# Where the operands of the three-pass products begin in SBUF: moved from 64 bytes past a multiple of 128 to multiples of 128

## The chip, the cores and the metric

The kernel runs on one core of one Trainium2 chip. The metric is the device time of one execution in microseconds; the time of a kernel is the median of several runs.

## What is computed

The reference is two stacked blocks on 256 tokens of 1024 features in float32. The first block has two layers, and each layer is a gated FFN (1024 to 2816 and back), a mixer (an SSD scan and a dilated attention side by side, both fed by one projection of the normalised rows, both joined by an output projection) and a second gated FFN. The second block, called the third part of the kernel below, is one layer: a hybrid mixer (a convolution and a gated linear attention) and a routed mixture of 32 experts of which each token uses two.

```python
def swiglu(x, w_gate, w_up, w_down):
    return (jax.nn.silu(x @ w_gate) * (x @ w_up)) @ w_down
...
    for i in range(DEPTH):
        x = x + 0.5 * swiglu(rms_norm(x, ffn1_norm[i]), ffn1_w_gate[i], ffn1_w_up[i], ffn1_w_down[i])
        h = rms_norm(x, mix_norm[i])
        proj = h @ w_in[i]
...
        x = x + jnp.concatenate([y_ssd, y_att], axis=-1) @ w_out[i]
        x = x + 0.5 * swiglu(rms_norm(x, ffn2_norm[i]), ffn2_w_gate[i], ffn2_w_up[i], ffn2_w_down[i])
```

## The kernel before, in words

**Three passes.** Every large product is made from float32 operands that are split into a high part (rounded to fp32r) and a low part (the rest, rounded to fp32r). `three` (line 818) issues three matmuls into the same PSUM bank: high weights by low rows (line 820), low weights by high rows (line 821), high weights by high rows (line 822). So one product of a 128x128 tile by 256 columns is three weight loads and three matmuls of 256 columns. ScalarE makes the high parts (lines 1919 and 2002 for weights), VectorE the low parts (lines 2566 and 2691), SyncE's queue loads the float32 weights into the four slots of `ring` and of `ring_d`.

**Order.** Each engine has its own program, and semaphores join them. TensorE goes through the four FFNs and the two mixers (`ffn`, `ssd_and_projections`, `attention_and_out`), then through the third part (`cols_split`, `toks_split` and others) and through the experts (`gathered_experts`). In an FFN, `gate_up` (line 943) makes one tile of 128 hidden features: 2 x 8 triples of matmuls of 256 columns, with weights as the stationary operand and the normalised rows `xh`, `xl` as the moving one. `down_turned` (line 962) then makes 8 triples of 256 columns with the hidden tile `hidh`, `hidl` as the moving operand. The last FFN uses `down` (line 982) instead: 4 triples of 512 columns, where the hidden tile is stationary and the weights move. There are 22 such tiles to an FFN. In a mixer, the first eight blocks of the projection move the rows; `project` (line 1086) has the rows stationary and moves the weights, 16 blocks of 16 triples. The output projection (`out_row`, line 1252) moves the mixed rows: their high parts lie where the rows lay, their low parts in `high_b` from `Y_LOW` on. In the third part `u2h`, `u2l` move in `cols_split` and are stationary in `toks_split`. The experts (lines 1548 to 1603) have two passes of 512 columns: `ue` is stationary at lines 1560 and 1562, the hidden tile `he` at lines 1586 and 1587, and the weights move.

In the rows below, a matmul's first input is the moving operand and its second the stationary one: `misc<-xhl,high_b` moves the rows over weights.

**Places.** All tensors lie in one row of bytes per partition, and the code computes their places. Counted from the first tensor, `xhl` (the rows of FFNs and mixers, line 229) begins at byte 127,680, which is 997 x 128 + 64; `hidhl` (the hidden tile, line 227) at 119,488, which is 933 x 128 + 64. `u2_rows` begins at 53,248 and `high_b` at 61,952, both multiples of 128, and the slots of the weights' high and low parts too. `in_z`, one of the homes of the output projection's high weights (`out_high`), begins at 94,912, which is 741 x 128 + 64. Into these tensors the code puts a shift, counted in floats: `SHIFT_X` for the rows of each FFN and mixer (numbered 0 to 5), `SHIFT_HID` for the hidden tile of each FFN, `SHIFT_U2` for `u2h` and `u2l`, `Y_LOW` for the low parts of the mixed rows. With the values before, the rows, the hidden tiles, `u2h`, `u2l` and the low mixed rows all begin 64 bytes past a multiple of 128. Each tensor has 128 floats of slack for the shift (`LINES`). Every tile inside them is 256 floats or 512 floats from the next, so that all tiles of one operand keep its remainder.

Of the kernel before, what the change touches and what calls it, by code (L numbers as in the profile page):

```python
# [18 lines left out]
KD = D // P  # L19
# [19 lines left out]
SLOT_D = D  # L39
LOAD = 16  # L40
LINES = 128
SHIFT_X = {0: 0, 1: 32, 2: 0, 3: 0, 4: 32, 5: 0}
SHIFT_HID = {0: 0, 1: 0, 2: 0, 3: 0}
SHIFT_U2 = 48
Y_LOW = 48

C_FFN1, C_MIX, C_FFN2, C_CW, C_CB, C_SSD, C_QN, C_KN = 0, 8, 16, 24, 88, 104, 112, 113
N_COLA = 114
# [90 lines left out]
def two_blocks(nc, d, out):  # L139
# [33 lines left out]
    with ctx:  # L173
# [16 lines left out]
        with nc.sbuf_tensor("pad_v2", [P, rings + A_V2], F32), nc.sbuf_tensor("in_v2", [P, KD, SEQ], F32R) as in_v2, \  # L190
                nc.sbuf_tensor("in_pc", [P, KD, SEQ], F32R) as in_pc, \
                nc.sbuf_tensor("in_rT", [P, KD, SEQ], F32R) as in_rT, \
                nc.sbuf_tensor("pad_osq", [P, A_OSQ - A_RT - KD * SEQ + SHIFT_U2], F32), \
                nc.sbuf_tensor("u2l", [P, KD, SEQ], F32R) as u2l:
# [6 lines left out]
        def beside(to):  # L201

            if to > low_at[0]:
                sb(f"pad{to}", [P, to - low_at[0]])
            low_at[0] = to

        def over(name, shape):
            low_at[0] += int(np.prod(shape))
            return sb(name, [P] + shape, F32R)
# [13 lines left out]
        def halves_of(a, first, k):  # L223
            n = k * SEQ
            return [a[:, first + i * n:first + (i + 1) * n].rearrange("p (k s) -> p k s", k=k) for i in range(2)]

        hidhl = over("hidhl", [2 * 2 * SEQ + LINES])
        beside(A_X)
        xhl = over("xhl", [2 * KD * SEQ + LINES])

        hid_at = {f: halves_of(hidhl, SHIFT_HID[f], 2) for f in SHIFT_HID}
        hidh, hidl = halves_of(hidhl, 0, 2)
        rows_at = {u: halves_of(xhl, SHIFT_X[u], KD) for u in SHIFT_X}
        xh, xl = halves_of(xhl, 0, KD)
        beside(ARENA)
        x = sb("x", [P, NT, D])
        x_rows = x[:, :, :]
# [119 lines left out]
        modt = arena[:, 0:2 * P]  # L357
        u2h = u2_rows[:, SHIFT_U2:SHIFT_U2 + KD * SEQ].rearrange("p (a b) -> p a b", a=KD)
        osq = q2k2
# [200 lines left out]
        def bank_of(m):  # L560
            return misc[:, m % 4, :]
# [111 lines left out]
        def y_low_of(k):  # L673

            first_ = Y_LOW + (1 - k // KD) * SLOT + k % KD * SEQ
            return high_b[:, :, :].rearrange("p a b -> p (a b)")[:, first_:first_ + SEQ]
# [1786 lines left out]
        def _(dve):  # L2463
# [434 lines left out]
            def attention(l):  # L2898
                m0 = FILL["att", l]

                def values_low(q):
                    dve.wait_ge(y_high, 7 * l + 3 + q + 1)
                    m = m0 + AF["Y", q]
                    first_ = Y_LOW + 2 * q * SEQ
                    dve.tensor_tensor(high_b[:, :, :].rearrange("p a b -> p (a b)")[:, first_:first_ + 2 * SEQ], bank_of(m),
# [656 lines left out]
```

## Time and profile before

| | |
|---|---|
| median of three runs | 2075.02 us (2074.14 to 2082.01) |
| profiled execution, first to last instruction | 2074.6 us |
| instructions | 37,951, of them 14,911 matmuls |
| TensorE matmuls busy | 2039.4 us, 98% |
| VectorE busy | 1695.1 us, 82% |
| ScalarE busy | 1223.3 us, 59% |
| GpSimd busy | 481.8 us, 23% |
| from HBM | 481.31 MB, mean 233 GB/s |

TensorE is busy throughout; a matmul's record is longer than the time until the next one begins, because matmuls overlap in the array. So the pace of TensorE is read from the starts of neighbouring matmuls, not from their durations.

### The profile page before, as it was taken

How to read it: one execution, taken by the hardware profiler on the slowest of the kernel's cores; microseconds unless marked ns; L12 is line 12 of the kernel's file. 1: busy time of each engine (PE TensorE's matmuls, PEld its weight loads, DVE VectorE, ACT ScalarE, POOL GpSimd, SP SyncE). 2: the span in 40 equal slices, each digit the busy share in tenths (PEclk: the TensorE clock that was granted, in tenths of full speed). 3: DMA queues.
4: the chain of work that ended last, by engine and by line, in shares of the span. 5: the costliest groups of instructions: out<-in, count | busy, mean ns of one | idle time of the engine just before them, and what ended most of it. 6: DMA issues, size and time to landing. Idle time of an engine off the chain costs nothing. (4 is left out here: it accounts for less than half of the span.)

```text
span 2074.6 us, 37951 instructions
## 1 busy us (share of the span) xinstructions
PE 2039.4 (98%) x14911; PEld 1891.6 (91%) x14911; DVE 1695.1 (82%) x2106; ACT 1223.3 (59%) x1535; POOL 481.8 (23%) x254
## 2 busy tenths in 40 slices
PE   9999999999999999999999999999999999999997
PEld 9999999999999999999999999999877777777775
DVE  6787868668677887868667767998799999999998
ACT  5335565654334444565654336444478888888886
POOL 4994000007941992000008920000000000000000
PEclk9999999999999999999999999999999999999999
DMA  9775554257765774544257754445669999999994
GB/s 267 270 253 182 164 162 148 97 170 236 253 225 184 257 258 161 177 151 160 82 173 244 262 173 146 129 142 177 240 262 370 370 375 367 372 367 369 368 373 189
DMA packets 239229, 483.74 MB, mean 233 GB/s; under 512 B 10644, under 2 KB 179008, under 8 KB 222752
## 3 DMA queue, kind: packets, MB, share of 16 engines
q1 hardware_dynamic: 227168, 444.11, 61.1%
q0 software_dynamic: 11360, 37.21, 5.4%
q8 instruction: 65, 1.06, 0.2%
q10 hardware_dynamic: 608, 1.12, 0.2%
q14 instruction: 28, 0.23, 0.0%
HBM read 481.31 MB, written 1.09 MB: 233 GB/s over the span
## 5 line engine op out<-in xcount | busy, mean ns | idle before, releaser
L821 PE MATMUL misc<-xhl,ring_low 128*128 128x256 f32 x1568 | 437.3, 279 | 0.0
L820 PE MATMUL misc<-xhl,high_b 128*128 128x256 f32 x1376 | 384.9, 280 | 0.0
L822 PE MATMUL misc<-xhl,high_b 128*128 128x256 f32 x1376 | 383.7, 279 | 0.0
L821 PEld LDWEIGHTS misc<-xhl,ring_low 128*128 128x128 f32 x1568 | 294.7, 188 | 0.8
L3305 DVE TENSOR_TENSOR ring_low<-ring,high_b 128x2048 fp32r<-128x2048 f32 x128 | 287.0, 2283 | 0.6 <-issue 0.6
L2566 DVE TENSOR_TENSOR ring_low<-ring,high_b 128x2048 fp32r<-128x2048 f32 x92 | 252.2, 2780 | 12.6 <-ACT high_b L1919 12.3
L820 PEld LDWEIGHTS misc<-xhl,high_b 128*128 128x128 f32 x1376 | 259.5, 189 | 0.9
L822 PEld LDWEIGHTS misc<-xhl,high_b 128*128 128x128 f32 x1376 | 260.0, 189 | 0.0
L2279 ACT ACTIVATE high_b<-ring 128x2048 fp32r<-128x2048 f32 x124 | 235.7, 1914 | 34.1 <-DMA ring<-in_w_dram 33.3
L1807 POOL TENSOR_SCALAR arena<-arena,cact 128x1024 f32<-128x1024 f32 x56 | 223.3, 3987 | 5.7 <-DMA arena<-in_w_ada_dram 2.4
L1951 ACT ACTIVATE misc<-arena 128x256 f32<-128x256 f32 x66 | 25.7, 389 | 309.4 <-DVE arena L2618 309.4
L1560 PE MATMUL misc<-high_b,u_rows 128*128 128x512 f32 x512 | 204.0, 399 | 1.9 <-DVE u_rows L3348 1.2
L1562 PE MATMUL misc<-ring_low,u_rows 128*128 128x512 f32 x512 | 199.8, 390 | 0.0
L1919 ACT ACTIVATE high_b<-ring 128x2048 fp32r<-128x2048 f32 x92 | 170.9, 1902 | 5.9 <-DMA ring<-in_ffn_w_up_dram 5.9
L1804 POOL TENSOR_SCALAR arena<-arena,cact 128x1024 f32<-128x1024 f32 x4 | 15.9, 3975 | 615.6 <-DVE hidhl L2593 607.7
L820 PE MATMUL acc<-hidhl,high_r 128*128 128x256 f32 x528 | 148.5, 281 | 0.9 <-DVE ring_d_low L2572 0.7
L3311 DVE TENSOR_TENSOR ring_d_low<-ring_d,high_r 128x1024 fp32r<-128x1024 f32 x128 | 147.9, 1214 | 0.5
L822 PE MATMUL acc<-hidhl,high_r 128*128 128x256 f32 x528 | 147.6, 280 | 0.0
L821 PE MATMUL acc<-hidhl,ring_d_low 128*128 128x256 f32 x528 | 147.6, 280 | 0.0
L820 PE MATMUL misc<-ring_low,xhl 128*128 128x256 f32 x512 | 145.8, 285 | 1.3 <-DVE arena L2792 1.3
L2284 ACT ACTIVATE high_r<-ring_d 128x1024 fp32r<-128x1024 f32 x128 | 129.3, 1051 | 9.6 <-DMA ring_d<-in_w_dram 8.5
L1560 PEld LDWEIGHTS misc<-high_b,u_rows 128*128 128x128 f32 x512 | 96.0, 188 | 35.7 <-DVE ring_low L3305 11.0
(494 smaller groups left out, 5559.1 us busy)
## 6 DMA issues: line engine op xcount, KB each, us to landing
ring<-in_w_dram SPq DMA_DIRECT2D x128, 1024.0 KB, 7.7
ring<-in_w_in_dram SPq DMA_DIRECT2D x72, 1024.0 KB, 5.4
ring_d<-in_w_dram SPq DMA_DIRECT2D x128, 512.0 KB, 4.9
ring<-in_ffn_w_gate_dram SPq DMA_DIRECT2D x44, 1024.0 KB, 5.4
ring<-in_ffn_w_up_dram SPq DMA_DIRECT2D x44, 1024.0 KB, 9.0
ring_d<-in_ffn_w_down_dram SPq DMA_DIRECT2D x88, 512.0 KB, 7.0
arena<-in_w_ada_dram POOLq DMA_DIRECT2D x48, 512.0 KB, 4.9
ring<-in_w_out_dram SPq DMA_DIRECT2D x20, 1024.0 KB, 4.9
```

The source lines that it names most:

```text
L820: pe.matmul(dst, wh, ml, start=start, stop=False, **kw)
L821: pe.matmul(dst, wl, mh, start=False, stop=False, **kw)
L822: return pe.matmul(dst, wh, mh, start=False, stop=stop, **kw)
L1560: pe.matmul(b, ue[:, k, half, :], expert_part(high_b, x)[:, kk, :], start=(k == 0), stop=False)
L1562: mm = pe.matmul(b, ue[:, k, half, :], expert_part(ring_low, x)[:, kk, :], start=False, stop=(k == KD - 1))
L1807: pool.tensor_scalar(row, row, cact[:, k:k + 1], None, ALU.mult).then_inc(pool_step, 1)
L1919: act.activation(high_b[:, s, :], ring[:, s, :], ACT.Copy).then_inc(high_in[s], 1)
L2279: act.activation(high_b[:, s, :], ring[:, s, :], ACT.Copy).then_inc(high_in[s], 1)
L2284: act.activation(high_r[:, s, :], ring_d[:, s, :], ACT.Copy).then_inc(high_in_d[s], 1)
L2566: dve.tensor_tensor(ring_low[:, s, :], ring[:, s, :], high_b[:, s, :].bitcast(F32), ALU.subtract)\
L3305: dve.tensor_tensor(ring_low[:, s, :], ring[:, s, :], high_b[:, s, :].bitcast(F32), ALU.subtract)\
L3311: dve.tensor_tensor(ring_d_low[:, s, :], ring_d[:, s, :], high_r[:, s, :].bitcast(F32), ALU.subtract).then_inc(low_in_d[s], 1)
```

## The change

The shifts get other values, and the two places that used a bare 0 follow them. No instruction, wait or transfer is added or removed, and none is moved in any queue.

```diff
-SHIFT_X = {0: 0, 1: 32, 2: 0, 3: 0, 4: 32, 5: 0}
-SHIFT_HID = {0: 0, 1: 0, 2: 0, 3: 0}
-SHIFT_U2 = 48
-Y_LOW = 48
+SHIFT_X = {0: 48, 1: 112, 2: 16, 3: 48, 4: 16, 5: 112}
+SHIFT_HID = {0: 48, 1: 16, 2: 112, 3: 48}
+SHIFT_U2 = 64
+Y_LOW = 32
...
-        hidh, hidl = halves_of(hidhl, 0, 2)
+        hidh, hidl = halves_of(hidhl, SHIFT_HID[0], 2)
...
-        xh, xl = halves_of(xhl, 0, KD)
+        xh, xl = halves_of(xhl, 16, KD)
```

A shift of 16, 48 or 112 floats is 64, 192 or 448 bytes, so the rows and hidden tiles now begin at multiples of 128. Taken by 512 bytes their remainders are 384, 256 and 128: rows 0 to 5 have 384, 128, 256, 384, 256, 128 (before: 192, or 320 in the two mixers), the hidden tiles of the four FFNs 384, 256, 128, 384 (before: 192). `u2h` and `u2l` have 256 (before: 192), the low mixed rows 128 (before: 192). The hidden tile of the experts and the high mixed rows use the two lines at the end of the diff: remainders 384 and 256.

## Rows read from the trace of the kernel before

**Rows 1.** The page: busy time by engine, and VectorE in 40 slices.
```profile
PE 2039.4 (98%) x14911; PEld 1891.6 (91%) x14911; DVE 1695.1 (82%) x2106; ACT 1223.3 (59%) x1535; POOL 481.8 (23%) x254
DVE  6787868668677887868667767998799999999998
```

**Rows 2.** TensorE's waits, longest first: who waited for whom, us, times, longest.
```profile
PE misc L1586 <- DVE hidhl L3330: 6.2, 17, 0.6
PE misc L842 <- ACT arena L2120: 2.7, 4, 0.7
```

**Rows 3.** Two stretches: busy time (instructions) by engine, clock, DMA share, GB/s.
```profile
14.00:198.00 184.00, 183.59 (x1557) 183.24 (x1557) 143.87 (x138) 75.23 (x81) 134.59 (x88) 1.00 0.76 242
1490.00:2070.00 580.00, 561.55 (x2872) 446.81 (x2870) 562.33 (x578) 486.79 (x553) 1.66 (x3) 0.99 0.88 342
```

**Rows 4.** TensorE in order of time in the second FFN: start, length, matmul.
```profile
514.17 0.28 PE L821 MATMUL misc<-xhl,ring_low 128*128 128x256 f32 x1
...
514.96 0.28 PE L822 MATMUL misc<-xhl,high_b 128*128 128x256 f32 x1
515.68 0.35 PE L820 MATMUL acc<-hidhl,high_r 128*128 128x256 f32 x1 [0.44 <-DVE ring_d_low L2572]
515.87 0.28 PE L821 MATMUL acc<-hidhl,ring_d_low 128*128 128x256 f32 x1
...
516.22 0.28 PE L821 MATMUL acc<-hidhl,ring_d_low 128*128 128x256 f32 x1
```

**Rows 5.** Stretches of 256-column triples with the longer spacing, columns as in rows 3.
```profile
19.00:196.00 177.00, 177.00 (x1505) 177.00 (x1504) 138.29 (x129) 69.21 (x68) 134.59 (x88) 1.00 0.75 239
213.30:243.80 30.50, 30.50 (x262) 30.50 (x261) 28.94 (x42) 18.02 (x20) 0.00 (x0) 1.00 0.57 173
252.00:292.00 40.00, 39.35 (x337) 39.12 (x336) 25.90 (x33) 27.97 (x40) 0.00 (x0) 1.00 0.53 159
516.00:628.00 112.00, 112.00 (x954) 112.00 (x953) 84.28 (x82) 44.14 (x42) 73.97 (x31) 1.00 0.70 231
...
872.20:912.00 39.80, 39.15 (x336) 38.91 (x335) 25.83 (x33) 27.84 (x40) 0.00 (x0) 1.00 0.51 159
...
sum 546.70, PE 545.40 PEld 544.93 DVE 426.51 ACT 257.42 POOL 241.27; mean PE 54.54 PEld 54.49 DVE 42.65 ACT 25.74 POOL 24.13
```

**Rows 6.** Stretches with the shorter spacing: two of them, and the sum of 19.
```profile
466.60:514.60 48.00, 48.00 (x426) 48.00 (x425) 38.38 (x36) 19.07 (x18) 35.52 (x15) 1.00 0.70 231
690.70:771.00 80.30, 80.30 (x711) 80.30 (x710) 64.86 (x60) 31.77 (x30) 75.81 (x32) 1.00 0.78 260
...
sum 262.10, PE 262.10 PEld 262.10 DVE 205.98 ACT 117.56 POOL 114.00; mean PE 13.79 PEld 13.79 DVE 10.84 ACT 6.19 POOL 6.00
```

**Rows 7.** Sum of 13 shorter stretches with the longer spacing, 339.4 to 1346.5.
```profile
sum 67.50, PE 67.50 PEld 67.50 DVE 61.88 ACT 33.94 POOL 0.00; mean PE 5.19 PEld 5.19 DVE 4.76 ACT 2.61 POOL 0.00
```

**Rows 8.** Experts, in order of time: hidden tile stationary, then `ue` (`u_rows`) stationary.
```profile
1614.04 0.39 PE L1587 MATMUL misc<-high_r,hidhl 128*128 128x512 f32 x1
...
1616.10 0.39 PE L1586 MATMUL misc<-ring_d_low,hidhl 128*128 128x512 f32 x1
...
1617.48 0.39 PE L1560 MATMUL misc<-high_b,u_rows 128*128 128x512 f32 x1
...
1619.75 0.39 PE L1560 MATMUL misc<-high_b,u_rows 128*128 128x512 f32 x1
```

**Rows 9.** Matmuls by tile: shortest, median and longest record in ns, first and last start.
```profile
L822 PE MATMUL misc<-xhl,high_b x1376: 276/281/286, 18.9 to 1241.9; 128*128 128x256 f32 x197
L822 PE MATMUL acc<-xhl,in_z x96: 279/281/283, 377.5 to 1065.0; 128*128 128x256 f32 x96
```

**Rows 10.** VectorE in the third part's long stretches, sum of eight.
```profile
sum 66.70, PE 66.70 PEld 66.70 DVE 64.95 ACT 30.59 POOL 0.00; mean PE 8.34 PEld 8.34 DVE 8.12 ACT 3.82 POOL 0.00
```

**Rows 11.** VectorE's subtraction of 2048 elements into `u2l` and into `ring_low`.
```profile
L3143 DVE TENSOR_TENSOR u2l<-arena,u_rows x1: 2291/2291/2291, 1437.0 to 1437.0; 128x2048 fp32r<-128x2048 f32 x1
L2957 DVE TENSOR_TENSOR ring_low<-ring,in_rT x4: 2280/2284/2286, 1260.4 to 1329.7; 128x2048 fp32r<-128x2048 f32 x4
```

## The prediction

> **What bounds the kernel now.** I read the page first: TensorE's matmuls are busy 98% of the span, VectorE 82%, and VectorE's slices reach nine tenths without a break only in the last quarter [rows 1]. Then the waits of TensorE: the longest in total is 6.2 us, at the experts' down product, and the next is 2.7 us [rows 2]. So up to the experts nothing keeps TensorE waiting, and what sets the time there is how closely its matmuls follow each other. In the experts, from 1490 us on, VectorE is busy 562.33 of 580 us, about as long as TensorE's 561.55 [rows 3]; a faster matmul is worth little there.
>
> The third view is TensorE in order of time. The reader is to see that the same matmul has two spacings. In the second FFN seven matmuls of 256 columns begin between 514.17 and 514.96 us, 113 ns apart; then TensorE waits 0.44 us for a low part, and after that three begin between 515.87 and 516.22 us, 117 ns apart [rows 4]. Tiles, places and shape are the same. Long stretches keep one or the other. From 19 to 196 us there are 1505 records; two or three of them were running as the window opened, since a record is 0.28 us long. That makes 177.00 us / 1502.6 = 117.8 ns [rows 5]. From 690.7 to 771 us it is 80.30 us / 708.6 = 113.3 ns [rows 6]. I call them the long and the short pace. The granted clock is 1.00 in both, which is the 2.4 GHz level, and TensorE is busy in all of either, so neither clock nor waiting makes the difference of 4.5 ns: 3.8% of the time at the long pace, 4.0% of that at the short one.
>
> **What the pace has to do with places.** In all these products one operand begins 64 bytes past a multiple of 128, and the other at a multiple. Three rows bear on what the change makes of it. The experts' hidden tile is such an operand, stationary under 512 moving columns: from 1614.04 to 1616.10 us nine matmuls, 228.9 ns each [rows 8]. Directly after, TensorE goes over to `ue`, where both operands are at multiples of 128, and settles at 2.27 us for ten, 227 ns [rows 8]. That is twice 113.4 ns, the short pace per column. Third, where both operands are 64 bytes past, in the products of `in_z`, the shortest of 96 records is 279 ns, whereas 276 ns stands among those of the rows over `high_b` [rows 9]; 276 is what the short pace leaves. So with no operand off the line there is one pace, the short one; with one off, both; with two off, only the long one. The first of the three is shown at 512 columns alone; that it holds at 256 is the step on which the forecast rests.
>
> **The change part by part.** It moves the starts of the rows, the hidden tiles, `u2h`, `u2l` and the low mixed rows to multiples of 128. Instructions, waits, queues and transfers stay, so no queue is passed and nothing new is waited for.
>
> *Products of the FFNs, mixers and third part.* Ten stretches at the long pace sum to 546.70 us [rows 5]. Two of them, 252 to 292 and 872.2 to 912 us, hold other work beside six calls of `project` each. The other eight are 466.9 us, and 3.82% of that is 17.8 us. The two hold 2 x 6 x 48 = 576 matmuls, at 4.5 ns 2.6 us. Thirteen shorter stretches sum to 67.50 us [rows 7], which gives 2.6 us. All of it lies on the path, as TensorE does nothing else there.
>
> *The last FFN's down product* has the hidden tile stationary under 512 columns, as in rows 8: 22 x 12 matmuls by 1.9 ns (228.9 less 227) is 0.5 us.
>
> *The experts' down product.* 512 matmuls by 1.9 ns are 1.0 us of TensorE. VectorE hides it [rows 3]; taken as 0, with 1.0 us as the far end.
>
> *The output projection.* Its stretches lie between the steps of attention and are short. By the code it has 14 x 8 x 3 split matmuls a layer, 672 in all, that could win 4.5 ns each, 3.0 us together, but `in_z` keeps its 64 bytes, so one operand stays off the line in part of them. I take 0 and keep 3.0 us as the far end.
>
> *Who writes and reads besides.* VectorE and ScalarE write the moved operands. The same subtraction of 2048 elements takes 2291 ns into `u2l`, which is 64 bytes past, and 2284 ns into `ring_low` at a multiple of 128 [rows 11]. So I take 0 for the writers; by this pair each of their writes may gain or lose 0.3% of itself, beside TensorE.
>
> *What is late next.* At the short pace the third FFN ran 711 matmuls without a stop, with VectorE busy 64.86 of 80.30 us and DMA engines at 0.78 [rows 6]; the FFNs can therefore run so throughout. In the third part the long stretches hold 64.95 us of VectorE in 66.70 us [rows 10]. Its share of the gain is 2.5 us and VectorE leaves 1.75, so I take 0.8 us off. In the mixers VectorE is busy 28.94 of 30.50 us [rows 5], and the 1.2 us won there just fits.
>
> **The sum**: 17.8 + 2.6 + 2.6 + 0.5 - 0.8 = 22.7 us. The profiled execution is 2074.6 us long, 0.4 us under the median, so 2051.9 becomes 2052 us for the median. With the far ends (5 us more won; the third part's remaining 1.7 and the mixers' 5 lost to VectorE) this case reaches from 2047 to 2059 us.
>
> **Rivals.** *Places don't decide the pace.* It is then picked where TensorE starts again after a wait. For it: in rows 4 the pace changes at a wait while every place stays. Nothing then alters the starts, and the time stays 2075 us. If the starts fall otherwise, the share of the long pace shifts: it is 614 us now [rows 5, 7], against 262 us of listed stretches at the short pace [rows 6] and 96 us for the last FFN's 20 tiles that are not listed (4.8 us each, as the two listed). Ten points of these 972 us are 3.8 us. Against it: in rows 9 all 192 products of `in_z` are alike, whatever came before, as only a cause in the places makes them. The Trainium skill, page "SBUF — State Buffer", section "SBUF: two separate sides", goes further and says that on the engines' side only the port pair shared by VectorE and GpSimd makes anyone wait, and that TensorE never does; by it a move within SBUF wins nothing, and the sum would be 0 and the time 2075 us. The trace speaks against that rule as far as it goes: one shape of matmul has two paces with TensorE never idle [rows 4 to 6].
>
> *Slower: like remainders collide.* What counts may be whether the two operands have the same remainder by 128, not how many are off. `in_z` under the mixed rows is alike in that, and has the long pace alone [rows 9]. After the change nearly all pairs are alike. The 262 + 96 us that are short now would then go long: 358 x 4.0% = 14 us, 2089 us. It decides as soon as more than 63% (614 of 972 us) of the triples end up long. Against it: `ue` and its weights are alike too, and have the best pace there is [rows 8].
>
> *The change does it only in part.* `in_z` stays where it is, since no shift reaches it. Its price is within the 3.0 us above.
>
> **How the numbers follow.** I give the forecast 0.56, the first rival 0.25 and the slower one 0.19. About 0.5%, 10.4 us, is what a measurement of this kernel can tell from no change. In the first rival that takes 27 points of share, from 63% to 36% or to 90%; I put 0.05 of its chance below, 0.17 within and 0.03 above. So faster is 0.56 + 0.05 = 0.61, same 0.17, slower 0.19 + 0.03 = 0.22. The range from 2047 to 2088 us holds the forecast and the first rival, and leaves out the slower one's point and the tails, some 2 in 10. The forecast's own range is 2047 to 2059 us.
>
> **What would show it.** Right: in the FFNs, mixers and third part the starts of 256-column matmuls lie 113 ns apart in every stretch, the median record of the rows over `high_b` falls from 281 to 276 ns, the experts' down product goes to 227 ns, and the first FFN ends some 7 us earlier. The first rival: both paces are still there, with changes at waits. The slower one: 281 ns as the median everywhere and 276 nowhere. I am wrong as well if the short pace comes and the time doesn't: then TensorE's waits for VectorE's low parts, next to nothing now [rows 2], have grown to the difference, most likely in the third part.

## The result and the profile after

The changed kernel takes 2109.69 us (median, 2106.03 to 2109.74) where the kernel before, run beside it, takes 2078.52 us (2074.14 to 2082.89). The ratio is 1.0156, with a 95% interval of 1.0133 to 1.0179: it is slower by 1.6%. The prediction was 2052 us, faster.

First the page of the changed kernel: the busy line and its three costliest groups (line, engine, tiles, count, busy us, mean ns of one, idle us before).

```profile
PE 2073.9 (98%) x14911; PEld 1925.7 (91%) x14911; DVE 1691.6 (80%) x2106; ACT 1224.2 (58%) x1535; POOL 478.5 (23%) x254
...
L821 PE MATMUL misc<-xhl,ring_low 128*128 128x256 f32 x1568 | 441.8, 282 | 0.0
L820 PE MATMUL misc<-xhl,high_b 128*128 128x256 f32 x1376 | 388.7, 283 | 0.0
L822 PE MATMUL misc<-xhl,high_b 128*128 128x256 f32 x1376 | 387.6, 282 | 0.0
```

TensorE's busy time grew by 34.5 us with the same count of matmuls [rows 1], and no other engine's grew by as much as 1 us (its weight loads, PEld, are its own). Now TensorE's waits, longest first.

```profile
PE misc L1586 <- DVE hidhl L3330: 6.8, 19, 0.6
PE misc L842 <- ACT arena L2120: 2.7, 4, 0.7
```

They are within 0.6 us of what they were [rows 2]. So it is the pace again. These are windows over the first, second and third FFN (columns as in [rows 3]).

```profile
26.00:196.00 170.00, 170.00 (x1435) 170.00 (x1435) 127.37 (x122) 64.73 (x61) 130.10 (x83) 1.00 0.75 239
465.00:638.00 173.00, 173.00 (x1444) 173.00 (x1443) 131.09 (x127) 65.03 (x63) 108.23 (x46) 1.00 0.70 231
660.00:830.00 170.00, 170.00 (x1435) 170.00 (x1435) 126.07 (x124) 64.54 (x62) 107.23 (x46) 1.00 0.69 228
```

Read as in the prediction, with 2.4 records off for those running as a window opens: 170.00 us / 1432.6 = 118.7 ns, 173.00 / 1441.6 = 120.0 ns, and 118.7 ns again. Both lie above the long pace of before (117.8 ns, [rows 5]), and the granted clock in these windows is 1.00 as it was. TensorE in order of time, at the place of [rows 4], shows that nothing is late:

```profile
514.36 0.28 PE L822 MATMUL misc<-xhl,high_b 128*128 128x256 f32 x1
514.48 0.28 PE L820 MATMUL acc<-hidhl,high_r 128*128 128x256 f32 x1
...
516.04 0.28 PE L821 MATMUL acc<-hidhl,ring_d_low 128*128 128x256 f32 x1
```

Fourteen spacings in 1.68 us, 120 ns each, through the change from the rows to the hidden tile. The same by tile (shortest, median and longest record):

```profile
L822 PE MATMUL misc<-xhl,high_b x1376: 274/282/285, 19.4 to 1264.8; 128*128 128x256 f32 x197
```

The median went from 281 to 282 ns [rows 9], and the shortest record is now 274 ns. The next table goes by stage. An FFN is taken from the start of the first to that of the last matmul of its hidden tile, a mixer is the stretch between two FFNs, and the third part goes from the first to the last matmul of `u2l`; beside each time stands the mean spacing of its 256-column triples.

| stage | remainders after, moving operands (by 512) | before: us, ns | after: us, ns | us more |
|---|---|---|---|---|
| first FFN | rows 384, hidden 384 | 176.0, 117.8 | 177.3, 118.7 | 1.3 |
| first mixer | rows 128, mixed 256 and 128 | 257.2, 116.4 | 260.5, 118.6 | 3.3 |
| second FFN | rows 256, hidden 256 | 177.5, 116.3 | 182.0, 120.0 | 4.5 |
| third FFN | rows 384, hidden 128 | 174.3, 115.4 | 178.3, 118.7 | 4.0 |
| second mixer | rows 256, mixed 256 and 128 | 256.1, 116.6 | 260.1, 119.3 | 4.0 |
| last FFN | rows 128, hidden 384 | 173.1, 113.8 | 178.3, 118.7 | 5.2 |
| third part | `u2` 256 | 201.5, 115.6 | 208.0, 119.9 | 6.5 |

That is 28.8 of the 33.3 us by which the two profiled executions differ (2107.9 and 2074.6). Of the FFNs, the first, which had none of the short pace, lost least, and the last, which had 90% of its spacings at 114 ns or less and has 2%, lost most.

Some 3 us of the difference are not the pace but the clock. Here is the start of the third part, before and after (columns as in [rows 3]):

```profile
1265.30:1269.50 4.20, 4.20 (x38) 4.20 (x37) 4.10 (x6) 2.71 (x3) 0.00 (x0) 1.00 0.02 4
```

```profile
1289.80:1294.00 4.20, 4.20 (x24) 4.20 (x24) 4.09 (x5) 2.81 (x3) 0.00 (x0) 0.59 0.02 4
```

After a stretch of smaller matmuls the profiled execution of the changed kernel had a mean granted clock of 0.59 there, partly at the 1.2 GHz level, and lost 1.5 us by it: three other kernels below with the same `u2` operands and 1.00 at that place (remainder 256, the changed kernel padded, the changed kernel with extra products) take 206.5 us for the third part, not 208.0. The stretch just ahead, with a mean clock of 0.79 instead of 0.88, took 16.0 us instead of 14.4. So the moved operands account for about 27.3 us of the table.

The experts' pass in order of time, hidden tile stationary under 512 columns, its remainder 384:

```profile
1645.26 0.39 PE L1586 MATMUL misc<-ring_d_low,hidhl 128*128 128x512 f32 x1
...
1648.52 0.39 PE L1560 MATMUL misc<-high_b,u_rows 128*128 128x512 f32 x1
```

Fourteen in 3.26 us are 232.9 ns each, 4 ns more than before [rows 8]; the stage of the experts, from the first to the last matmul of line 1560, grew from 536.0 to 537.2 us only.

### The profile page after: what moved, and what is told of

Same layout as the page of the kernel before. It is cut to its first block and busy times, and to the rows that moved or that the text cites. A ratio compares the mean times of both kernels' runs of the same rounds, so it can differ in the third digit from the quotient of the medians.

```text
span 2107.9 us, 37951 instructions
## 1 busy us (share of the span) xinstructions
PE 2073.9 (98%) x14911; PEld 1925.7 (91%) x14911; DVE 1691.6 (80%) x2106; ACT 1224.2 (58%) x1535; POOL 478.5 (23%) x254
## 5 line engine op out<-in xcount | busy, mean ns | idle before, releaser
L821 PE MATMUL misc<-xhl,ring_low 128*128 128x256 f32 x1568 | 441.8, 282 | 0.0
L1807 POOL TENSOR_SCALAR arena<-arena,cact 128x1024 f32<-128x1024 f32 x56 | 217.6, 3885 | 7.2 <-DMA arena<-in_w_ada_dram 3.8
L1804 POOL TENSOR_SCALAR arena<-arena,cact 128x1024 f32<-128x1024 f32 x4 | 15.3, 3836 | 633.3 <-DVE hidhl L2593 623.8
```

Of the source, the lines that this page charges most:

```text
L821: pe.matmul(dst, wl, mh, start=False, stop=False, **kw)
L1807: pool.tensor_scalar(row, row, cact[:, k:k + 1], None, ALU.mult).then_inc(pool_step, 1)
```

## The experiments

The theory after the result: operands that begin alike (with the same remainder by 128) collide, 64 bytes apart they don't, and which of the two paces comes 64 bytes apart is picked where TensorE starts again. Each kernel is the one before but for the edit shown. Where one time is given, it is one run. "Short share" is the part of a stage's 256-column spacings of 114 ns or less.

### All moved operands alike: 256, and 0

```diff
-SHIFT_X = {0: 0, 1: 32, 2: 0, 3: 0, 4: 32, 5: 0}
-SHIFT_HID = {0: 0, 1: 0, 2: 0, 3: 0}
-SHIFT_U2 = 48
-Y_LOW = 48
+SHIFT_X = {0: 16, 1: 16, 2: 16, 3: 16, 4: 16, 5: 16}
+SHIFT_HID = {0: 16, 1: 16, 2: 16, 3: 16}
+SHIFT_U2 = 64
+Y_LOW = 32
...
+        hidh, hidl = halves_of(hidhl, 16, 2)
...
+        xh, xl = halves_of(xhl, 16, KD)
```

> Every row, hidden tile and u2 operand gets the remainder 256 by 512 bytes, where the changed kernel has 384, 128 and 256 mixed (the low mixed rows keep 128, as in the changed kernel). Theory 'like remainders' (a triple is slow when moving and stationary operand have the same remainder by 128, and the remainder by 512 picks which slow pace): the pace is that of the changed kernel's second FFN, second mixer and third part, 120.0 ns, in all FFNs, mixers and the third part; the first, third and last FFN and first mixer lose 1 ns on 119, so about 2115 us. Rival 'starts decide' (the pace is picked where TensorE starts again after a wait): paces mixed over the stages, 2075 to 2110 us.

For remainder 0 the shifts are 80 (rows, hidden tiles, both bare zeros), 0 (`SHIFT_U2`) and 0 (`Y_LOW`).

> The same with remainder 0 by 512 bytes, which is also that of the weights. 'Like remainders': slow everywhere, 119 ns or more, never 113 ns; 2105 us or more, the worst if the full 512 bytes count. 'Starts decide': mixed paces, 2075 to 2110 us.

Measured: 2109.22 and 2111.92 us, beside 2078.63 us for the kernel before. The first is 6 us under what was expected of it: its FFNs and mixers take 5.5 us more than the changed kernel's, about as expected, and the third part, at the full clock from its start, and the experts take less. A window over the first FFN of the first kernel, then of the second:

```profile
26.00:196.00 170.00, 170.00 (x1419) 170.00 (x1418) 125.35 (x121) 64.71 (x61) 127.17 (x83) 1.00 0.74 239
```

```profile
26.00:196.00 170.00, 170.00 (x1419) 170.00 (x1418) 125.16 (x121) 64.69 (x61) 130.72 (x83) 1.00 0.74 239
```

Both are 170.00 / 1416.6 = 120.0 ns, and so are the second and third FFN, where no start picks anything else; the last FFN, with 512-column matmuls between, has 119.9 on the mean. The weights' halves begin at remainder 0. So in these kernels a matmul of 256 columns whose operands begin 0 or 256 bytes apart (by 512) has one pace, the slowest seen. At 512 columns these places are the best; the experts with remainder 0, in order of time:

```profile
1649.79 0.39 PE L1586 MATMUL misc<-ring_d_low,hidhl 128*128 128x512 f32 x1
...
1652.06 0.39 PE L1560 MATMUL misc<-high_b,u_rows 128*128 128x512 f32 x1
...
1654.33 0.39 PE L1560 MATMUL misc<-high_b,u_rows 128*128 128x512 f32 x1
```

Ten hidden-tile matmuls in 2.27 us, 227 ns, as `ue` after them. Remainders 0 and 256 are best for 512 columns and worst for 256.

### All moved operands 64 bytes from a multiple of 128: 64, 320, 448

```diff
+SHIFT_X = {0: 96, 1: 96, 2: 96, 3: 96, 4: 96, 5: 96}
+SHIFT_HID = {0: 96, 1: 96, 2: 96, 3: 96}
+SHIFT_U2 = 16
+Y_LOW = 16
```

The bare zeros become 96 too. For 320 the values are 32, 80 and 16, for 448 they are 64, 112 and 16. `Y_LOW` is 16 (64 bytes) in all three.

> All of them at remainder 64 by 512 bytes, 64 past a multiple of 128 as in the kernel before, but at another multiple. 'Like remainders': operands are unlike again, so only 113.3 and 117.8 ns occur, in a mixture, and the time comes back to 2050 to 2090 us. 'Starts decide': likewise mixed, but 119 or 120 ns occur as well.

> All of them at 320 by 512 bytes, which in the kernel before only the mixers' rows have (the low mixed rows at 64). Unlike by 128, so 113.3 and 117.8 ns alone. If a start picks between the two and the exact place shifts the pick: another mixture than in the kernel before, 2050 to 2095 us, with stretches changing at waits. If 192 is what gives the short pace: 117.8 everywhere as with 64, 2096 us.

> All moved operands at 448 by 512 bytes (the low mixed rows at 64). Unlike by 128: 113.3 and 117.8 ns alone. If after 512 columns only the place 192 leads to the short pace, the last FFN stays at 117.8 ns as with 64 and 320, about 2090 to 2096 us; if 448 is like 192 there, the last FFN is at 113.9 ns on average and the time 2070 to 2085 us.

Measured: 2096.14, 2089.79 and 2076.2 us (before: 2078.63, 2076.33 and a median of 2079.56 of 13 runs). The first missed what was expected of it. One window of each, in that order: the third FFN with 64 and with 320, and the second FFN with 448.

```profile
655.00:825.00 170.00, 170.00 (x1445) 169.98 (x1445) 126.86 (x127) 66.31 (x64) 107.47 (x46) 1.00 0.68 229
```

```profile
655.00:825.00 170.00, 170.00 (x1446) 169.98 (x1445) 126.26 (x127) 66.31 (x64) 107.55 (x46) 1.00 0.69 229
```

```profile
510.00:630.00 120.00, 119.08 (x1033) 118.75 (x1032) 93.12 (x91) 47.31 (x46) 77.20 (x34) 1.00 0.73 244
```

The first two are 117.8 ns (170.00 / 1442.6 and 1443.6). With 64 and 320 all four FFNs keep the long pace throughout (short share 0%, spacings 117.8 ns); with 448 the short share is 0, 70, 78 and 90%, and the third window, with waits of 0.92 us in it, has 119.08 / 1030.6 = 115.5 ns. In the mixers the shares are 23 and 6% (64), 26 and 28% (320), 27 and 6% (448). No spacing settles at 118.7 or 120 in any of the FFNs. So all these places have the same two paces, and of the 20 us between the first and the last of these kernels 17 lie in the seven stages, most of it in how much of each pace they got.

### 32 and 16 bytes off those places

```diff
+SHIFT_X = {0: 8, 1: 8, 2: 8, 3: 8, 4: 8, 5: 8}
+SHIFT_HID = {0: 8, 1: 8, 2: 8, 3: 8}
+SHIFT_U2 = 56
+Y_LOW = 24
```

The bare zeros become 8: remainder 224, and 96 for the low mixed rows. The second kernel has 4, 52 and 20 instead: 208, and 80.

> All of them 32 bytes off the kernel before's places: 96 past a multiple of 128. 'Like remainders': the operands are unlike, so 113.3 and 117.8 ns, 2050 to 2090 us, and no 119 or 120 ns. A rival that only multiples of 64 bytes line up for good: a pace that isn't among those seen, and if it is worse than 118 ns more than 2090 us.

> Kernel before, all moved operands 16 bytes off its places (80 past a multiple of 128). If the pace grows step by step towards like remainders (117.8 at a distance of 64, 118.3 at 32, 118.7 or 120 at 0): 118.0 ns or so, and no 113.3, 2095 us. If only a few places matter: 113.3 and 117.8 mixed, 2050 to 2095 us.

Measured: 2098.64 and 2100.22 us, beside 2078.63 and 2076.33. The first FFN of each:

```profile
26.00:196.00 170.00, 170.00 (x1439) 170.00 (x1438) 125.63 (x122) 64.65 (x61) 132.40 (x84) 1.00 0.75 239
```

```profile
26.00:196.00 170.00, 170.00 (x1429) 170.00 (x1428) 122.23 (x122) 64.75 (x61) 127.97 (x83) 1.00 0.75 239
```

118.3 and 119.2 ns. Neither is a pace seen before, and both missed what the theory expected: two ways, alike and unlike, aren't enough. Nor is it a matter of distance alone, since 16 bytes from the good place is worse than 32. Nor does the place settle it alone: in the third part of the second kernel `u2h` and `u2l`, at 208 too, move over the weights at 117.8 ns.

### The places of all tensors moved together

```diff
+        sb("lead", [P, 16])
```

This pads 64 bytes ahead of the first tensor, in the kernel before and in the changed one, so that the weights move with the rows.

> The kernel before with 64 bytes of padding ahead of all tensors: the weights now begin 64 past a multiple of 128, the rows, hidden tiles and u2 at multiples of 128. Theory 'unlike remainders are fast, whichever operand is off' (relative): only 113.3 and 117.8 ns as in the kernel before, 2065 to 2095 us. Rival 'a moving operand at a multiple of 128 is slow, whatever the weights are' (absolute): 118.7 to 120 ns in the FFNs, and about 2105 us.

> The changed kernel with the same 64 bytes ahead of all tensors: rows, hidden tiles, u2 and weights all begin 64 past a multiple of 128. Relative: the operands are alike, so the changed kernel's paces stay (118.7 ns in the first, third and last FFN, 120.0 ns in the second), about 2108 us. Absolute: no operand at a multiple of 128, so 113.3 and 117.8 ns and 2065 to 2095 us.

Measured: 2078.38 us (before 2076.33) and 2105.25 us. First the kernel before with the pad, in windows of [rows 5, 6]; then the changed kernel with the pad, in the windows shown for it above.

```profile
19.00:196.00 177.00, 177.00 (x1505) 177.00 (x1505) 130.99 (x129) 69.27 (x68) 130.63 (x88) 1.00 0.75 239
466.60:514.60 48.00, 48.00 (x426) 48.00 (x425) 38.37 (x36) 19.07 (x18) 35.52 (x15) 1.00 0.70 232
...
690.70:771.00 80.30, 80.30 (x711) 80.30 (x710) 64.86 (x60) 31.77 (x30) 75.81 (x32) 1.00 0.79 260
```

```profile
465.00:638.00 173.00, 173.00 (x1444) 173.00 (x1443) 131.04 (x126) 64.92 (x63) 108.22 (x46) 1.00 0.70 231
660.00:830.00 170.00, 170.00 (x1435) 170.00 (x1434) 126.00 (x124) 64.45 (x62) 107.66 (x46) 1.00 0.69 228
```

The counts of matmuls in these windows are the same to the last one. What counts is where the two operands begin relative to each other; where either lies by itself changes nothing at a step of 64 bytes.

### One part alone: hidden tiles, rows

```diff
+SHIFT_HID = {0: 48, 1: 16, 2: 112, 3: 48}
...
+        hidh, hidl = halves_of(hidhl, 48, 2)
```

> One part of the change alone: the hidden tiles at multiples of 128 (384, 256, 128, 384, and 384 for the experts), rows and the rest as before. If each product pays by its own pair of operands: the 24 down products of a tile go to 118.7 or 120 ns and the 48 of gate and up keep 113.3 or 117.8; 1 to 3 us in each of the first three FFNs, 2079 to 2085 us. If a like pair also throws its neighbours out of the short pace, the FFNs have no 113 ns left: some 5 us more, up to 2090 us.

```diff
+SHIFT_X = {0: 48, 1: 112, 2: 16, 3: 48, 4: 16, 5: 112}
...
+        xh, xl = halves_of(xhl, 16, KD)
```

> The other part alone: the rows of FFNs and mixers and the high mixed rows at the changed kernel's places, hidden tiles, u2 and low mixed rows as before. By its own pairs: gate and up (48 of 72 matmuls of a tile, 48 beside 12 wide ones in the last FFN) and the mixers take the changed kernel's paces; of the change's 33 us about 7 are the third part's and stay away, the hidden tiles' share too; 2094 to 2102 us.

Measured: 2081.12 and 2093.35 us, beside 2079.56. With the hidden tiles alone the mean spacings in the FFNs are 116.9, 115.8, 116.9 and 115.7 ns, with short shares of 30, 58, 29 and 47%: the down product pays by its own pair, and the rows next to it still reach the short pace. The rows alone cost 14 us, just under what was expected, and the third part, whose operands they leave alone, keeps its 201.5 us. But like operands don't have one pace for each place: with the rows alone the last FFN, whose rows have remainder 128 as in the changed kernel, runs at 119.8 ns, where the changed kernel has 118.7; the hidden tile under the 512-column products between differs. The two kernels add up to 15 us, not 31: `u2h` and `u2l` (5.0 us), the low mixed rows, which neither kernel moves, and the clock at the third part are not in it, and short shares came out otherwise (the first FFN is 1.4 and 0.6 us faster than before in the two kernels, and 1.3 us slower with both parts). How the rest divides was not measured.

### What turns one pace into the other

An extra matmul of 512 columns, whose bank the next product writes over, ahead of every fourth tile of the first three FFNs, 15 in all:

```diff
+                    if reset and not g:
+                        pe.matmul(b, high_part(n)[:, 0, cs], xh[:, 0:2, :], start=True, stop=True,
+                                  skip_group_check=True)
...
-                        gate_up(m0, n0, u, i, j + 2)
+                        gate_up(m0, n0, u, i, j + 2, reset=not j and f < 2 * DEPTH - 1)
```

> The kernel before with one more matmul of 512 columns ahead of every fourth tile of the first three FFNs (15 in all, 0.23 us each, into a bank that the tile then overwrites), as the last FFN has 512 columns ahead of each tile and then falls into 113 ns every time. Theory 'the start picks between the two paces of unlike operands': the first three FFNs go to 113.3 ns within some five matmuls and keep it; of 177 + 112 + 34 + 45 us at the long pace most is won, 3.8%, less 3.5 us for the products: 8 to 11 us faster, about 2066 us, and faster than both kernels. Rival 'the last FFN is short because its own operands are': the three FFNs keep their long stretches, and it is 3 us slower than before.

Measured: 2074.66 us (10 runs, 2071.68 to 2080.85) beside 2079.56 (13 runs), ratio 0.9978 (0.9965 to 0.9991): a small gain, and half of what was expected. TensorE in order of time around the second product, then windows between the products:

```profile
59.95 0.28 PE L821 MATMUL acc<-hidhl,ring_d_low 128*128 128x256 f32 x1
60.07 0.28 PE L822 MATMUL acc<-hidhl,high_r 128*128 128x256 f32 x1
60.18 0.39 PE L954 MATMUL misc<-xhl,high_b 128*128 128x512 f32 x1
60.41 0.28 PE L820 MATMUL misc<-xhl,high_b 128*128 128x256 f32 x1
60.52 0.28 PE L821 MATMUL misc<-xhl,ring_low 128*128 128x256 f32 x1
...
61.35 0.28 PE L822 MATMUL misc<-xhl,high_b 128*128 128x256 f32 x1
```

```profile
28.00:60.00 32.00, 32.00 (x285) 32.00 (x284) 18.88 (x23) 13.02 (x12) 22.75 (x36) 1.00 0.87 254
129.00:162.00 33.00, 33.00 (x283) 33.00 (x282) 24.40 (x23) 12.69 (x12) 31.31 (x13) 1.00 0.78 261
649.00:681.00 32.00, 32.00 (x284) 32.00 (x284) 24.54 (x25) 12.70 (x12) 14.87 (x6) 1.00 0.66 221
683.00:715.00 32.00, 32.00 (x274) 32.00 (x273) 27.62 (x23) 12.27 (x11) 29.97 (x15) 1.00 0.70 240
717.00:748.00 31.00, 31.00 (x276) 31.00 (x275) 21.88 (x23) 11.87 (x11) 29.39 (x12) 1.00 0.78 267
```

The reader is to see 113 ns ahead of the product and 117.5 behind it (eight in 0.94 us from 60.41), with no wait anywhere. In the windows it goes 113.2 (32.00 / 282.6), then 117.6; and in the third FFN 113.6, 117.8, 113.3: one product turns the pace over, whichever it was. Of the 15 it did so at all 13 behind which the next matmul began on time, 226 to 234 ns later; at 459.20 and 648.51 us the next one began 302 and 306 ns later, and the pace stayed long at the first and turned at the second. A late start can also change it without a product (in the second FFN the product at 493.42 us brought the short pace, and from 499.10 us, where the next start came 160 ns later, it was long again), but need not: in the first FFN two starts that came 0.89 and 0.42 us after the one before left it as it was. So the product doesn't pick the short pace, it swaps, which accounts for a gain short of what was expected. What the swaps leave behind is passed on: here is the last FFN, which the edit doesn't touch, in the kernel before and in this one.

```profile
1082.00:1246.00 164.00, 164.00 (x1201) 154.12 (x1200) 119.50 (x125) 63.22 (x62) 102.91 (x44) 1.00 0.69 230
```

```profile
1080.00:1244.00 164.00, 164.00 (x1175) 154.20 (x1174) 118.80 (x120) 59.87 (x58) 105.70 (x44) 1.00 0.67 226
```

With all its places as before its short share went from 90% to 0 (117.8 ns), and it took 4.1 us more; the profiled execution is the slowest of the ten. If a swap is what the product does, two in a row must change nothing:

```diff
+                    if reset and not g:
+                        for _ in range(2):
+                            pe.matmul(b, high_part(n)[:, 0, cs], xh[:, 0:2, :], start=True, stop=True,
+                                      skip_group_check=True)
```

> The kernel before with two extra 512-column products ahead of every fourth tile of the first three FFNs (30 in all, 6.8 us). In the run with one, each extra product turned the pace over: long to short and the next time short to long. If a wide product turns it over, two leave it as it was: the first FFN stays at 117.8 ns after each pair, no change of pace at them anywhere; 2080 to 2090 us. If it merely draws lots, paces change at some of the pairs.

Measured: 2076.58 us, beside 2076.52. Windows over the first and second FFN, each with five pairs of extra products in it:

```profile
26.00:196.00 170.00, 169.27 (x1479) 168.32 (x1478) 129.87 (x127) 67.35 (x68) 132.28 (x84) 1.00 0.77 246
458.00:632.00 174.00, 174.00 (x1473) 173.68 (x1472) 129.73 (x127) 66.29 (x64) 107.66 (x46) 1.00 0.69 234
```

More records in 4 us less: the first FFN is short through all its pairs (99%), the second long from its first pair on (2%), and the third short from its first (96%). At 13 of the 15 pairs the next matmul began on time, 460 to 462 ns after the first of the pair, and none of them changed the pace. Both that did, the first of the second and of the third FFN, were late, 570 and 534 ns. A single product, ahead of the second tile of the first FFN alone, should then set that FFN right:

```diff
-                gate_up(m0, n0, u, 0, 1, u > 0)
+                gate_up(m0, n0, u, 0, 1, u > 0, reset=not f)
```

> The kernel before with a single extra 512-column product, in the first FFN ahead of its second tile. Turned over once from the long pace, the first FFN runs at 113.3 ns to its end: 6.8 us less 0.23 us, the stages behind it as before, so some 6 us faster than before, about 2072 us. If the pace there isn't kept, or the later stages' starts fall otherwise, between 2070 and 2083 us.

Measured: 2071.9 us (12 runs, 2068.8 to 2079.31) beside 2076.52 (23 runs, 2067.52 to 2081.3), ratio 0.999 (0.9974 to 1.0006): no gain that can be told. Two windows, and TensorE in order of time between them:

```profile
19.30:97.50 78.20, 78.20 (x693) 78.20 (x692) 60.92 (x60) 31.21 (x30) 65.62 (x61) 1.00 0.85 263
99.00:196.00 97.00, 96.81 (x822) 96.57 (x822) 76.19 (x71) 39.06 (x41) 63.21 (x28) 1.00 0.67 224
```

```profile
97.72 0.28 PE L822 MATMUL misc<-xhl,high_b 128*128 128x256 f32 x1
98.15 0.35 PE L820 MATMUL acc<-hidhl,high_r 128*128 128x256 f32 x1 [0.15 <-DVE ring_d_low L2575]
...
99.40 0.28 PE L821 MATMUL acc<-hidhl,ring_d_low 128*128 128x256 f32 x1
```

The FFN ran at 113.2 ns (78.20 / 690.6) up to a wait of 0.15 us for a low part that is not there in [rows 5], and at the long pace after it. The faster stretch ran into a new wait, and behind that wait the pace was long.

The same 15 products in the changed kernel, where the theory has no second pace to turn to:

> The changed kernel with one extra 512-column product ahead of every fourth tile of the first three FFNs. Like operands have one pace, so nothing is turned over: 118.7 ns in the first and third FFN and 120.0 ns in the second, and 3.5 us more than the changed kernel, about 2112 us. If like operands have a short pace too that no start had met, 113 ns shows up behind some of the products.

Measured: 2107.39 us. The first FFN again:

```profile
26.00:196.00 170.00, 170.00 (x1430) 169.78 (x1430) 128.92 (x121) 64.72 (x61) 130.08 (x83) 1.00 0.75 239
```

Five of the 1430 are wide, and the others come to 118.7 ns (168.9 / 1422.6, at 0.23 us for a wide one), as without them; the second FFN has 120.0, the third 118.7, and nowhere is there a stretch at 113. Alike, no product brought a short pace. The first three FFNs took 1.2 us more each than in the changed kernel, as expected of five products each; the time came out 5 us under what was expected because the third part, with the full clock at its start, took 3.9 us less together with the stretch ahead of it, and the rest 1.9 us less.

Last, the places and the product together: 448 for all, the one product in the first FFN, and 256 for the hidden tile of the last FFN and of the experts, which is stationary under 512 columns. Of the bare zeros, the hidden tile's becomes 16 and the rows' 64:

```diff
+SHIFT_X = {0: 64, 1: 64, 2: 64, 3: 64, 4: 64, 5: 64}
+SHIFT_HID = {0: 64, 1: 64, 2: 64, 3: 16}
+SHIFT_U2 = 112
+Y_LOW = 16
...
+                gate_up(m0, n0, u, 0, 1, u > 0, reset=not f)
```

> Rows, hidden tiles and u2 at 448 by 512 bytes (unlike), as in the run that had the second to the last FFN mostly at 113.3 ns and the first at 117.8; with the one extra product in the first FFN; and the hidden tile of the last FFN and of the experts, stationary under 512 columns, at 256, where 512 columns ran at 227 ns. Theory: 6.6 us off the first FFN and 0.5 us off the last one: about 2069 us, faster than both kernels. Rival: the starts of later stages fall otherwise once the first FFN is shorter, and the gain is lost there: 2074 to 2085 us.

Measured: 2077.18 us (12 runs), ratio 1.0007 (0.9994 to 1.002): not faster. The first and second FFN now had short shares of 74 and 97%, and the third, the last and the mixers 33, 4 and about 10%. What two stages won the others lost, with their places the same as in the kernel with 448 for all but for the last FFN's hidden tile; the last FFN went from 90 to 4%.

## Why the prediction was wrong

*What bounds the kernel*: held. TensorE's starts set the time up to the experts, nothing waits more than it did, and the stage table follows the spacing. The granted clock is 1.00 on both sides up to the third part; some 3 us of the difference are a lower clock around its start.

*The step that failed* is the one the prediction named as its footing: that the pace with no operand off the line, "shown at 512 columns alone", holds at 256. It doesn't. At 512 columns operands that begin alike have 227 ns, the best pace; at 256 they have 120.0 ns, the worst, in both kernels that have nothing else. The three terms that rest on it, 17.8, 2.6 and 2.6 us won, became some 27 us lost. The shortest record of 276 ns, which the prediction took for a mark of the short pace, is none: the changed kernel has records down to 274 ns and no FFN at that pace, so the sign given for the slower rival, "276 nowhere", was no sign of it.

*Its second leg* was misread too. The products of `in_z` were taken as pairs with both operands off the line, but only two of their three matmuls are: line 821 has `ring_low` as the stationary operand. Those records were of a mixed triple and said little on alike operands; and the row shows 96 records, not the 192 that the prediction calls alike. The change made those two pairs unlike and the pair of line 821 alike, and the mean spacing of these triples went from 117.9 to 117.0 ns. At 288 matmuls that is 0.3 us won, so the third rival weighed little.

*The 512-column term*, 0.5 us won, had the wrong sign: the hidden tile went to remainder 384, 232.9 ns instead of 228.9 in the experts, and 231.3 instead of 229.0 in the last FFN, 0.6 us lost. Remainder 0 gives the 227 that was assumed. "At a multiple of 128" was too coarse.

*Writers and readers at nothing*: consistent with VectorE's busy time, 1695.1 before and 1691.6 us after. What VectorE would allow at the short pace was not put to the test by this change; with the pairs of extra products the first FFN ran short throughout, and TensorE was idle for 0.73 of 170 us there.

*The first rival* (places don't decide) fell: the sets of remainders tried gave FFNs paces from 113.3 to 120.0 ns, and the kernels with remainder 0 or 256 have a single one. Its mechanism is nevertheless real 64 bytes apart, where the pace is picked at a start and kept; there the wide products, and the last FFN behind them, show it with all places the same.

*The slower rival* (like remainders collide) named the mechanism as far as multiples of 64 bytes go (16 and 32 bytes off, unlike operands were slower than the long pace too), and its price was too small: 14 us, for 358 us at the short pace turned long. The slow pace isn't the long one: over the seven stages it is 119.1 ns on the mean, and it takes the long stretches as well. With 614 x 1.3 / 117.8 + 358 x 5.8 / 113.3 it is 6.8 + 18.3 = 25 us, near the 27.3 left of the table without the clock. The evidence held against it, `ue` and its weights, was the same 512-column row that misled the forecast. So 2109.69 us lies beyond the range's 2088, which had left that rival's point out.

## What to carry to other kernels

Where matmuls run back to back, read the pace from their starts, by column count: a row at 512 columns says nothing of 256. For such three-pass products with 256 moving columns, let moving and stationary operand begin 64 bytes apart by 128; for 512 columns, 0 or 256 bytes apart by 512 (227 ns, against 229 at 192 and 448, 232 at 384 and 233 at 64 and 320, medians in the experts). When a stage has two paces with the same places, compare many runs, and don't credit a change of places with what a start picked.

## What the runs showed that was not expected

The mean spacing of 256-column matmuls in the FFNs by the start of the moving operand relative to the stationary one, by 512 bytes, with nothing waiting:

| apart | ns |
|---|---|
| 0, 256 | 120.0 |
| 128, 384 | 118.7 |
| 208 | 119.2 |
| 224 | 118.3 |
| 64, 192, 320, 448 | 113.3 or 117.8 |

The means in the second to fourth row are of uneven spacings, 114 to 124 ns; those of the first row are even. Two stages fall out of the table: the last FFN with the rows alone moved (128 apart, 119.8 ns) and the third part with `u2` at 208 (117.8 ns). At 64 and 320 the FFNs showed only the longer of the last row's two, in one run each; the short one was there in the mixers (up to 28%). One 512-column product swaps the two and a pair of them does not, where the next start is on time. What picks at a start after a wait, and why places matter at all, stays open; that the picks make the spread of the kernel before (2067.52 to 2081.3 us in 23 runs) fits their size and was not shown. The clock around the start of the third part, which differs between executions, is another cause of spread, up to 4 us between the profiled ones.

The Trainium skill, page "SBUF — State Buffer", section "SBUF: two separate sides", has TensorE never waiting on anyone at its ports; here a change of places alone went with some 27 us lost in the stages, and the trace shows no wait for it. The Trainium skill, page "TensorE: Matmul & The Clock Gate", section "Back-to-back issue gap", gives an isolated gap of N / 2.4 + 2.5 ns, which for 256 columns is an estimate of 109.2 ns; the shortest pace that any stretch here settled at is 113.2 ns.
